# A decoder layer on eight cores: the two heads of a softmax unit stacked in 128 partitions

## What was changed

The scores of a unit's two heads go to partitions 0 to 63 and 64 to 127 of the bank, 256 columns wide. For units 2 to 5 one fp32r product, `pick` by `bias_rows`, first writes mask plus decay for both heads; each head's fp32 product then adds to it. `bias_rows` holds the mask in 64 rows and the decay in two parts of fp32r (`hi`, `lo`); `pick` chooses the rows of a head, and is built at slots 19 and 20. The mask comes by a DMA of its own. The row maximum reads the bank directly, the exponential is one instruction that also sums its rows, the scaling is one instruction, and two transposes of 128 columns take the place of four of 64.

```diff
 C_ALL = C_FOLD + T
 L_UPTO, L_MASK, L_ALL = 0, SEQ, 2 * SEQ
 
+B_HI, B_LO, B_SLOT = T, T + 32, 19
 
 def taker(g):
...
         own_tmp = keys[:].rearrange("p k m -> p (k m)")[:, 0:KT * TH].rearrange("p (k m) -> p k m", k=KT)
         x2_sq = merged[:]
         f_rows, f_sum = key_sq[0:2 * FH, 0, 0:SEQ], key_sq[0:2 * FH, 0, SEQ:SEQ + FH]
-        prob = sb("prob", [T, 2, SEQ])
+        prob = sb("prob", [2 * T, SEQ])
         prob_t = sb("prob_t", [P, 4, T])
-        col, late = sb("col", [P, C_ALL]), sb("late", [P, L_ALL])
+        col, late = sb("col", [P, C_ALL]), sb("late", [P, SEQ])
+        bias_rows, pick = sb("bias_rows", [P, SEQ], F32R), sb("pick", [P, FH, T], F32R)
 
         wf_parts = o_fox[:].rearrange("p c m -> p (c m)")[:, 0:2 * FH * KT + P]
-        decay = sb("decay", [FH, SEQ])
         ss_part = sb("ss_part", [P, QUARTERS, SEQ])
         ones = sb("ones", [P, P])
         sm = sb("sm", [P, 160])
...
         key_ss, key_var, key_root, key_inv, key_tmp, key_scale = (small(2 * CHUNKS) for _ in range(6))
         q_gain = small(3)
         z, z_neg, z_abs, z_exp, nlf = (small(2 * FH) for _ in range(5))
-        row_max, neg_max, row_sum, row_inv = small(2), small(2), small(2), small(2)
+        row_max, neg_max, row_sum, row_inv = small(1), small(1), small(1), small(1)
 
         ident, fold = col[:, C_ID:C_ID + P], col[:, C_FOLD:C_FOLD + T]
-        upto, mask = late[:, L_UPTO:L_UPTO + SEQ], late[0:T, L_MASK:L_MASK + SEQ]
+        upto, mask = late[:], prob_t[0:T].rearrange("p c m -> p (c m)")
 
         bank_all = ctx.enter_context(nc.psum_tensor("bank", [P, 8, 512], F32))
         bank = [bank_all[:, i, :] for i in range(8)]
...
         wf_ready, f_made, f_copied, f_summed, abs_ready, exp_ready, one_more, log_ready = (
             sem("wf_ready"), sem("f_made"), sem("f_copied"), sem("f_summed"), sem("abs_ready"), sem("exp_ready"),
             sem("one_more"), sem("log_ready"))
+        mask_landed, picks_cleared, picked = sem("mask_landed"), sem("picks_cleared"), sem("picked")
         nlf_ready, decay_made, decay_ready = sem("nlf_ready"), sem("decay_made"), sem("decay_ready")
         squared, norm_summed, norm_var_ready, norm_root, normed = (
             sem("squared"), sem("norm_summed"), sem("norm_var_ready"), sem("norm_root"), sem("normed"))
...
                     if n == (CTX_AT[j] - 1 if j < 2 else CTX_AT[j - 2] + RING):
                         load_context(j)
                 if n == 18:
-                    sp.dma_start(late[:], t_in["in_late"]).then_inc(late_landed, 16)
+                    sp.dma_start(late[:], t_in["in_late"][:, L_UPTO:L_UPTO + SEQ]).then_inc(late_landed, 16)
+                    sp.dma_start(mask, t_in["in_late"][0:T, L_MASK:L_MASK + SEQ]).then_inc(mask_landed, 16)
             for j in range(OUT_COLS // COLS):
 
                 sp.wait_ge(out_ready, j + 1)
...
             def unit_events(n):
                 for u, s in enumerate(UNIT_AT):
                     attn = attn_bank(u)
-                    scores = (attn[0:T, :] if u < 2 else prob[:].rearrange("p h m -> p (h m)")).rearrange(
-                        "p (h m) -> p h m", h=2)
                     if n == s + 4:
                         act.wait_ge(max_ready, u + 1)
                         if u:
 
                             act.wait_ge(prob_turned, u)
-                        for i in range(2):
-                            ins = act.activation(prob[:, i], scores[:, i], ACT.Exp, bias=neg_max[0:T, i:i + 1])
-                        ins.then_inc(exped, 1)
+                        act.activation(prob[:], attn[:, 0:SEQ], ACT.Exp, bias=neg_max, accum_out=row_sum
+                                       ).then_inc(exped, 1)
                     if n == s + 6:
                         act.wait_ge(sum_inverted, u + 1)
-                        for i in range(2):
-                            ins = act.activation(prob[:, i], prob[:, i], ACT.Copy, scale=row_inv[0:T, i:i + 1])
-                        ins.then_inc(prob_ready, 1)
+                        act.activation(prob[:], prob[:], ACT.Copy, scale=row_inv).then_inc(prob_ready, 1)
                     if n == s + 9:
                         act.wait_ge(prob_turned, u + 1)
                         if u:
...
                             "p (c m) -> p c m", c=count), ACT.Copy).then_inc(o_hi, 1)
 
             def f_events(n):
+                if n == B_SLOT + 1:
+                    act.wait_ge(picks_cleared, 1)
+                    act.activation(pick[0:T], ident[0:T, 0:T].unsqueeze(1).to_broadcast([T, FH, T]), ACT.Copy)
+                    act.activation(pick[B_LO:B_LO + FH], ident[B_LO:B_LO + FH, B_LO:B_LO + FH].unsqueeze(2).to_broadcast(
+                        [FH, FH, T]), ACT.Copy).then_inc(picked, 1)
                 if n == F_SLOT + 7:
                     act.wait_ge(abs_ready, 1)
                     act.activation(z_exp, z_abs, ACT.Exp, scale=-1.0).then_inc(exp_ready, 1)
...
             def unit_events(n):
                 for u, s in enumerate(UNIT_AT):
                     attn = attn_bank(u)
-                    scores = attn[0:T, :].rearrange("p (h m) -> p h m", h=2)
                     if n == s + 2:
                         dve.wait_ge(scored, u + 1)
-                        if u:
-
-                            dve.wait_ge(prob_turned, u)
-                        src = scores
-                        if u >= 2:
-                            dve.wait_ge(late_landed, 16)
-                            step(dve.tensor_tensor(prob[:], scores, mask.unsqueeze(1).to_broadcast([T, 2, SEQ]),
-                                                   ALU.add))
-                            src = prob[:]
-                        step(dve.tensor_reduce(row_max[0:T, :], src, AX_X, ALU.max))
-                        dve.tensor_scalar(neg_max[0:T, :], row_max[0:T, :], -1.0, None, ALU.mult).then_inc(max_ready, 1)
+                        step(dve.tensor_reduce(row_max, attn[:, 0:SEQ], AX_X, ALU.max))
+                        dve.tensor_scalar(neg_max, row_max, -1.0, None, ALU.mult).then_inc(max_ready, 1)
                     if n == s + 4:
                         dve.wait_ge(exped, u + 1)
-                        step(dve.tensor_reduce(row_sum[0:T, :], prob[:], AX_X, ALU.add))
-                        dve.reciprocal(row_inv[0:T, :], row_sum[0:T, :]).then_inc(sum_inverted, 1)
+                        dve.reciprocal(row_inv, row_sum).then_inc(sum_inverted, 1)
                     if n == s + UNIT_SLOTS:
                         dst, c, count = (o_mem, 4 * u, 4) if u < 2 else (o_fox, 2 * (u - 2), 2)
                         dve.wait_ge(o_hi, u + 1)
...
                                           ).then_inc(o_ready, 1)
 
             def f_events(n):
+                if n == B_SLOT:
+                    dve.memset(pick[:].bitcast(F32), 0.0)
+                    step(dve.memset(bias_rows[:].bitcast(F32), 0.0))
+                    dve.sem_inc(picks_cleared, 1)
+                    dve.wait_ge(mask_landed, 16)
+                    dve.tensor_copy(bias_rows[0:T], mask)
+                    dve.tensor_copy(pick[B_HI:B_HI + FH], ident[B_HI:B_HI + FH, B_HI:B_HI + FH].unsqueeze(2).to_broadcast(
+                        [FH, FH, T])).then_inc(picked, 1)
                 if n == F_SLOT - 2:
 
                     v = wf_parts[:, 0:2 * FH * KT].rearrange("p (k a h) -> p a k h", a=2, h=FH)
...
                     dve.scalar_tensor_tensor(nlf, z_neg, 0.0, z_abs, ALU.max, ALU.add).then_inc(nlf_ready, 1)
                 if n == F_SLOT + 11:
                     dve.wait_ge(decay_made, 1)
-                    dve.tensor_copy(decay[:], norm_bank[0:FH, 0:SEQ]).then_inc(decay_ready, 1)
+                    hi, lo = bias_rows[B_HI:B_HI + FH], bias_rows[B_LO:B_LO + FH]
+                    step(dve.tensor_copy(hi, norm_bank[0:FH, 0:SEQ]))
+                    dve.tensor_tensor(lo, norm_bank[0:FH, 0:SEQ], hi.bitcast(F32), ALU.subtract).then_inc(decay_ready, 1)
 
 
             dve.memset(ones[:], 1.0)
...
                         pe.wait_ge(act_took, taker(GR[k_block, 1])[1])
                         pe.wait_ge(normed, NORMS.index(GR[q_block, 0]) + 1)
                         if u == 2:
+                            pe.wait_ge(picked, 2)
                             pe.wait_ge(decay_ready, 1)
+                        if u >= 2:
+                            pe.matmul(attn[:, 0:SEQ], pick[:, h0:h0 + 2].rearrange("p h m -> p (h m)"), bias_rows[:],
+                                      start=True, stop=False)
                         for i in range(2):
-                            dst = attn[0:T, SEQ * i:SEQ * (i + 1)]
+                            dst = attn[T * i:T * (i + 1), 0:SEQ]
+                            h = h0 + i
                             if u < 2:
-                                h = h0 + i
                                 for a in range(2):
                                     ins = pe.matmul(dst, q_mem[:, 2 * h + a, :], keys[:, 2 * h + a, :], start=a == 0,
```

(15 more changed lines are left out.)

## The computation

```python
def _forgetting_attention(q, k, v, log_f):          # 8 heads of 128
    c = jnp.cumsum(log_f, axis=1).transpose(0, 2, 1)
    ...
        logits = jnp.einsum('bhqd,bhkd->bhqk', qb, kh) * scale
        logits = logits + (cb[..., None] - c[:, :, None, :])
        logits = jnp.where(pb[:, None] >= kpos[None, :], logits, -jnp.inf)
        p = jax.nn.softmax(logits, axis=-1)
        return jnp.einsum('bhqk,bhkd->bhqd', p, vh)

def _memory_attention(qm, mem, ...):                # 4 heads of 256
    logits = jnp.einsum('bshd,bmhd->bhsm', qm, km) / math.sqrt(MEM_HEAD_DIM)
    p = jax.nn.softmax(logits, axis=-1)
    out = jnp.einsum('bhsm,bmhd->bshd', p, vm)

def reference(x, mem, ...):
    h = _rms(x, norm1_g)
    proj = h @ w_in                                 # conv, fox, mem and gate columns
    ...
    merged = g[:, :, 0] * o_conv + g[:, :, 1] * o_fox + g[:, :, 2] * o_mem
    x = x + merged @ w_out
    h2 = _rms(x, norm2_g)
    return x + jnp.square(jax.nn.relu(h2 @ w_up)) @ w_down
```

## Baseline

| | before |
|---|---|
| median of 3 runs | 862.48 us (860.59 to 864.6) |
| profiled execution, its own time | 864.81 us |
| its span, slowest core (all: 849.2 to 863.3) | 863.3 us |
| PE busy | 749.1 us (87%) |
| DVE busy | 715.3 us (83%) |
| ACT busy | 638.4 us (74%) |
| weight queue, share of 16 DMA engines | 96.2% |
| chain that ended last | PE 47%, DMA 33%, DVE 9%, ACT 5% |

### One profiled run, no edit

The page is one execution under the profiler, slowest core; times in us unless marked ns, Lnnn a source line. Parts: engine busy times, 40 slices in busy tenths (PEclk is TensorE's granted clock), DMA queues, the critical chain, the costliest instruction groups (busy, mean ns, idle before and its releaser), DMA issues.

```text
span 863.3 us, 11959 instructions; the slowest of 8 cores (849.2 to 863.3 us)
## 1 busy us (share of the span) xinstructions
PE 749.1 (87%) x3316; PEld 552.6 (64%) x3316; DVE 715.3 (83%) x823; ACT 638.4 (74%) x807; POOL 0.2 (0%) x4
## 2 busy tenths in 40 slices
PE   3699999999899999999999868778787788777776
PEld 2467687887688878877778655556555455444443
DVE  4888788799997688997779899899888788888685
ACT  3866778879896698987677676667777667766665
POOL 0000000000000000000000000000000000000000
PEclk9999999999999999999999999979999999999999
DMA  8999999999999899999999999999999999999995
GB/s 246 315 318 299 339 329 335 339 309 310 321 292 321 273 316 342 340 300 299 293 308 336 342 343 337 330 310 328 339 348 345 324 335 347 343 320 342 341 299 174
DMA packets 41823, 274.67 MB, mean 318 GB/s; under 512 B 4640, under 2 KB 5024, under 8 KB 9888
## 3 DMA queue, kind: packets, MB, share of 16 engines
q1 hardware_dynamic: 41760, 273.92, 96.2%
HBM read 273.64 MB, written 0.26 MB: 317 GB/s over the span
## 4 chain that ended last, share of the span: by engine, by line
PE 47%; DMA 33%; DVE 9%; ACT 5%; issue 4%; SPq 1%; DVEq 0%; ACTq 0%
DMA raw<-in_w 33%; PE bank L1019 12%; PE bank L1020 11%; DVE wlo L645 7%; PE bank L985 6%; PE bank L987 5%; PE bank L986 5%; ACT whi L411 4%; PE bank L1040 3%; DVE parts L682 1%; PE bank L1125 1%; PE bank L1105 1%; PE bank L1106 1%; PE bank L992 1%; SPq L383 0%
## 5 line engine op out<-in xcount | busy, mean ns | idle before, releaser
L645 DVE TENSOR_TENSOR wlo<-raw,whi 128x1024 fp32r<-128x1024 f32 x498 | 583.7, 1220 | 95.8 <-ACT whi L411 91.5
L411 ACT ACTIVATE whi<-raw 128x1024 fp32r<-128x1024 f32 x498 | 498.6, 1053 | 175.4 <-DMA raw<-in_w 173.0
L1019 PE MATMUL bank<-whi,h_parts 128*128 128x512 f32 x256 | 112.4, 439 | 39.8 <-DVE wlo L645 39.5
L1019 PE MATMUL bank<-whi,own_parts 128*128 128x512 f32 x288 | 117.4, 408 | 3.3 <-DVE wlo L645 3.3
L1020 PE MATMUL bank<-wlo,own_parts 128*128 128x512 f32 x288 | 114.1, 396 | 0.0
L985 PE MATMUL bank<-whi,parts 128*128 128x512 f32 x256 | 101.3, 396 | 6.0 <-DVE wlo L645 4.4
L1020 PE MATMUL bank<-wlo,h_parts 128*128 128x512 f32 x256 | 103.7, 405 | 0.0
L1019 PEld LDWEIGHTS bank<-whi,h_parts 128*128 128x128 f32 x256 | 49.9, 195 | 83.0 <-issue 75.6
L987 PE MATMUL bank<-wlo,parts 128*128 128x512 f32 x256 | 99.9, 390 | 0.0
L986 PE MATMUL bank<-whi,parts 128*128 128x512 f32 x256 | 99.8, 390 | 0.0
L1019 PE MATMUL bank<-whi,parts 128*128 128x512 f32 x128 | 56.2, 439 | 26.7 <-DVE wlo L645 21.4
(11 more groups left out here) (166 smaller groups left out, 682.5 us busy)
## 6 DMA issues: line engine op xcount, KB each, us to landing
raw<-in_w SPq DMA_DIRECT2D x249, 1024.0 KB, 11.5
raw<-in_w SPq DMA_DIRECT2D x28, 256.0 KB, 13.3
ctx_raw<-in_mem_t SPq DMA_DIRECT2D x4, 512.0 KB, 10.6
ctx_raw<-in_x_t SPq DMA_DIRECT2D x4, 512.0 KB, 8.3
own_raw<-in_own_t SPq DMA_DIRECT2D x1, 528.0 KB, 5.5
late<-in_late SPq DMA_DIRECT2D x1, 256.0 KB, 11.5
out<-out_sb SPq DMA_DIRECT2D x2, 128.0 KB, 7.0
col<-in_col SPq DMA_DIRECT2D x1, 203.0 KB, 2.5
```

The lines of the kernel that those rows point to most:

```text
L411: act.activation(whi[:, n % HI_RING, s], raw[:, n % RING, s], ACT.Copy).then_inc(hi_ready, 1)
L645: dve.tensor_tensor(lo[:, s], src[:, s], hi[:, s].bitcast(F32), ALU.subtract).then_inc(lo_ready, 1)
L1019: pe.matmul(acc(b, 0), lhs, hi[:, kk, :], start=first, stop=False)
```

## Timing with the edit

Faster: a run takes 0.91% less time than it did.

The changed kernel takes 855.1 us (median of 5 runs, 854.45 to 857.73) where the kernel before took 862.48 us (median of 5 runs beside it, 860.59 to 864.83). The ratio is 0.9909, with a 95% interval of 0.9884 to 0.9933: faster by 0.9%, or 7.8 us by the ratio. The profiled execution took 855.42 us, and its slowest core spanned 853.9 us (all: 847.0 to 853.9).

A forecast was written before the change was run, and what follows sets the result against it. TensorE was taken to bound 365 to 465 us, the weight stream what follows. TensorE would save 1.0 us in each of four forgetting units, 4.1 us, about 3.5 arriving: 862.5 - 3.5 = 859.0 us, between 855.5 and 862.5.

The forecast's parts named there:

- TensorE bounds the stretch from 365 to 465 us, the stream what follows: Four forgetting units: TensorE busy all 100 us, DMA share 0.94; from 465 us the weight stream bounds, DMA share 0.99.
- VectorE's and ScalarE's relief is off the path: Each forgetting unit: mask addition (0.68 us) and row sum (0.67 us) go; VectorE waits 11.6 us for scores there.
- A forgetting unit loses two decay products of 0.57 us and gains an fp32r product of 0.12: TensorE, four forgetting units: the exchange saves 1.0 us a unit, 4.1 us over four.
- The two score products stay at 0.58 us each: TensorE, forgetting units: each head's score product keeps its 0.58 us, so no gain was counted.
- The memory units may add a little through shorter row work: The two memory units: shorter row work may add a little gain; no size given.
- The transposes pass as many columns as before, and the restart may give some tenths: TensorE: transposes pass unchanged column counts; a smoother restart of the weight products afterwards may give some tenths.
- Most of it arrives, as the DMA has idle time to fill: Up to 465 us the DMA idles about 6 us, so about 3.5 us of the roughly 4 reach the end.

## Review

### Why the prediction was right about the limiting engine and wrong in its size

The main cause of the 7.8 us is TensorE: the change takes 10.2 us out of its work in the six softmax units. Of these 4.0 us (4 x 0.58 + 2 x 0.85) come because the score products of the two heads, written to the lower and the upper 64 partitions, run at the same time; about 4 us come from the fp32r product, 0.12 us on the chain, which stands in each forgetting unit in place of two decay products of 0.57; and 2.2 us (6 x 0.36) come from the transposes. With the heads made to follow each other by a wait, which itself cost TensorE 1.4 us, and nothing else undone, the gain fell from 7.8 to 2.7 us (ratio 0.9969 against 0.9909). With the heads overlapping and the fp32 decay products kept, it was 6.4 us (ratio 0.9926); with the heads left side by side and only the fp32r product brought in, 1.7 us (ratio 0.998).

The split between overlap and fp32r product depends on which is counted first. Where the fp32 decay products are kept and overlap too, overlap alone is worth 6.2 us of TensorE's time (8.4 less 2.2 for the transposes), and the fp32r product adds 1.8. What the transposes alone are worth in the kernel's time, no run shows.

| what ran | TensorE's time taken out | ratio (95%) | gain |
|---|---|---|---|
| the change | 10.2 us | 0.9909 (0.9884 to 0.9933) | 7.8 us |
| the change, VectorE and ScalarE loaded as before | 10.2 | 0.9936 (0.9909 to 0.9964) | 5.5 |
| heads stacked, fp32 decay, products in pairs | 8.4 | 0.9926 (0.9897 to 0.9954) | 6.4 |
| the change, one head after the other | 4.8 | 0.9969 (0.9937 to 1.0) | 2.7 |
| heads stacked, fp32 decay, head by head | 3.9 | 0.9984 (0.9964 to 1.0003) | 1.4 |
| fp32r product alone, heads side by side | 3.1 | 0.998 (0.9955 to 1.0006) | 1.7 |
| no change but VectorE relieved (mask left out) | 0 | 0.9985 (0.9965 to 1.0006) | 1.3 |

The second column is worked out from the starts of TensorE's instructions: from the start of the instruction ahead of a unit's scores or transposes to that of the second weight product behind them, waits for other engines left out, summed over six units, and taken from the kernel before. The gain is about three quarters of it in the change and in the kernel with the pairs. It is about half or less in the other kernels, but the intervals there still hold three quarters: the single gains are known to 2 to 3 us.

Point by point:

- *TensorE bounds the stretch from 365 to 465 us, the stream what follows.* It held. TensorE was busy in all of the 100 us before, and the larger gains came where more was taken from it. But 2.4 of the 10.2 us lie in the two memory units, ahead of this stretch, where TensorE was idle for 2.6 us between 200 and 260 us before the change already.
- *VectorE's and ScalarE's relief is off the path.* It held as to the main part. With the mask addition and the row sum taken from the kernel before, and TensorE as it was, the ratio was 0.9985 (0.9965 to 1.0006), a gain of 1.3 us. With the heads stacked but the decay products kept head by head, which already gives ScalarE its single instructions, the whole gain was 1.4 us. The changed kernel with VectorE loaded as before still gained 5.5 us. Whether a share of up to some 3 us hangs on VectorE and ScalarE is left open.
- *A forgetting unit loses two decay products of 0.57 us and gains an fp32r product of 0.12.* It held: the new product stands on the chain with 0.12 us. That is the 1.0 us a unit that was forecast, 4.1 us over four.
- *The two score products stay at 0.58 us each.* This step failed: it left the overlap of the two heads out of the sum. The two together take 0.58 us, so each forgetting unit lost 0.58 us more, 2.3 us over four. The change itself hints at it: the two products of 64 output columns write different halves of the 128 partitions, where before both wrote the first.
- *The memory units may add a little through shorter row work.* The same step failed there. Their eight products went from 1.87 to 1.02 us on TensorE, 0.85 us in each of two units, 1.7 us in all.
- *The transposes pass as many columns as before, and the restart may give some tenths.* This term was sized too low. Two of 128 columns with the weight product behind them take 0.46 us where four of 64 took 0.82, in six units 2.2 us. Behind the scores the restart did not get shorter: the first weight product there takes 0.43 us on the chain, as before.
- *Most of it arrives, as the DMA has idle time to fill.* It held, with 7.8 of 10.2 us, a little less than the forecast share. The stream moved 320 GB/s in the stretch instead of 305; with VectorE alone relieved it moved 307. TensorE now stands idle there for 1.2 to 2.8 us on the eight cores; that this is the 2.4 us that did not arrive is likely, but not shown.

So the sum should have read 4 x 1.60 + 2 x 0.85 + 6 x 0.36 = 10.3 us of TensorE (10.2 by the starts) where it read 4.1. Three quarters of it, the share that the change is now known to have brought, are 7.7 us where 3.5 were forecast.

The Trainium skill, "TensorE: Matmul & The Clock Gate", section "Part 3: Packing small matmuls", says that products which fill fewer than 128 columns of the array can each be given a tile of it, chosen by the partition at which the output starts, and then run concurrently. The trace agrees: the four score instructions of two heads take 0.58 us where the two of one head took 0.58.

The order of the products matters too, which was not foreseen. With the heads stacked but a 128-row score product and an 8-row decay product issued for one head and then for the other, a unit took 2.29 us, as if they weren't stacked; with the same eight instructions in pairs of equal height (the same number of rows), 1.16 us. The Trainium skill, "TensorEngine Tiling (Array Packing)", section "Key Properties", says that tiles work independently but that a change of the tiling mode drains the engine. The traces agree in what they show, that no product started alongside one of another height; that a drain is the mechanism no run here shows.

### What to carry to other kernels

When a change moves a product to other output partitions, ask of each neighbouring pair of products whether they now write different halves of the partitions, and price such a pair as one: here two heads' score products took 0.58 us together, as one head's had. Issue the pair with no product of another height between them, since one between them took away the whole gain in a forgetting unit's scores (2.29 us against 1.16). Where TensorE is busy all the time and VectorE waits for it, work taken from VectorE buys little: 7.6 us less of it gained 1.3 us (-0.5 to 3.0).

### What the runs showed of the hardware

- Two fp32 products of 128 rows, 64 output columns and 256 moving columns, one written to partitions 0 to 63 and one to 64 to 127, take 0.58 us together, as one does alone. This holds also where the program gives all of the first head's products ahead of the second's: eight instructions of a memory unit took 1.02 us, and 1.01 to 1.02 where the heads took turns.
- The overlap is lost when an 8-row product stands between the two of 128 rows: 2.29 us against 1.16 for the same eight instructions in pairs of equal height.
- Where TensorE waits by a semaphore for its own last product, the wait cost about 0.2 us between two heads of a forgetting unit: 0.80 us from the first head's start to the second's, less the 0.58 of the product.
- Two transposes of 128 columns from 128 partitions cost TensorE less than four of 64 columns from 64 partitions: with the weight product behind them 0.46 against 0.82 us on the chain.
